# Attention sinks as a 257th column of negated masked rows, and differential maxima taken in pairs

## The chip, the cores and the metric

The kernel runs on one core of a Trainium2 chip. The metric is the device time of one execution in microseconds. All data is float32.

## What is computed

Two encoder layers over 256 tokens of width 1024. In each layer the normed input is projected, three groups of attention heads run on the result, their outputs are projected back and added, and a mixture of 32 experts (top 2 inside the top group of 8) follows. Only the attention maps matter for this change. There are 20 maps of 256 x 256 per layer: six of latent attention (MLA), six windowed ones with a sink logit (SWA), and eight of differential attention, which are used in pairs:

```python
# SWA: the sink is one more logit of the softmax, and its column is dropped
s = jnp.where(valid[None, :, None, None], s, -jnp.inf)
p = jax.nn.softmax(jnp.concatenate([s, sink_logit], axis=-1), axis=-1)[..., :-1]
# differential: two maps, one subtracted from the other with a learned factor
p = jax.nn.softmax(s.astype(jnp.float32) * scale, axis=-1)
attn = p[:, :, 0] - lam * p[:, :, 1]
```

## The kernel before

Tokens lie on the 128 partitions in two tiles (`TT = 2`). Each engine runs its own instruction stream, written out by hand; semaphores tie the streams together. A layer goes through these stages: input projection (TensorE, weights streamed in), low-rank projections and rotary embedding, the **map loop**, the output projection, the router, and the expert stage. In the expert stage 48 units of 2 MB per layer are streamed through a ring of ten buffers in on-chip memory. The loads of a layer's first units wait on `freed_attn`: buffers 0 to 4 may be filled when the keys of the differential heads (`dk`) begin to be turned (L637), buffer 5 when the output projection has begun its last bank (L666), buffers 6, 7 and 9 at the router's first matmul (L773), buffer 8 a little later (L780). Every later unit waits until TensorE has used up the unit that lay in its buffer.

The map loop is software-pipelined. All engines go through steps `t_`; step t begins map t, and later parts of earlier maps follow in the same step:

- TensorE (L682 on): scores of map t (L678; two maps at a time for SWA at even t, four at a time for differential at t = 12 and 16), parts of a waiting projection (`project_in(9, ...)`, L584), the transpose of unit t-3 (L709), the output product with the values (L737 for a pair of heads, L744 for a differential head), and from t = 12 on parts of the output projection (L663). A unit is a map of MLA or SWA, or a differential pair: unit 12 is maps 12 and 13, unit 13 is maps 14 and 15, and so on. At t = 10 it turns `dk` (L633).
- VectorE (L1169 on): the negated row maxima `nmax` of map t, then for map t-1 the reciprocal of the row sums (L1205) and the scaling of the probabilities (L1209). SWA maps first get the mask added, with the maximum taken along (L1178, written to `masked`), then the sum of the previous map gets its sink term (`add_sink`, L1166), and `nmax` is made from the maximum and the sink (L1184). At t = 1 and 9 a rotary product for `dk` is in this stream (L1095). Units 1, 3 and 5 of the transposes are copied out here (L1196).
- ScalarE (L936 on): the exponentials of map t with their row sums (L947), for SWA after `esink`, the exponential of the sink (L943); then the copy of the transpose of unit t-3 (L957) and the copy of a finished pair of heads (L961).
- GpSimd (L1041 on): the additions of the rotary embedding, `r` = 0 to 11. The last two, r = 10 and 11 (L1022, 256 columns), are for `dk` and wait for VectorE's rotary products of t = 1 and t = 9.

Order inside an engine is fixed by the code. Where an engine waits, all that is behind it in its stream waits too.

Of the kernel before, what the change touches and what calls it, by code (L numbers as in the profile page):

```python
# [10 lines left out]
ACT = mybir.ActivationFunctionType  # L11
AX = mybir.AxisListType.X

P = 128
D = 1024
T = 256
TT = T // P
# [158 lines left out]
def encoder_kernel(nc, const, x_in, w_in, w_up, w_out, w_units, final_norm, out):  # L176
    def sb(name, shape, dt=F32):
        return nc.alloc_sbuf_tensor(name, shape, dt)
# [52 lines left out]
    kro = sb("kro", [P, TT, ROPE])  # L231
    qTs = last[:, 2048:2816].rearrange("p (c t) -> p c t", c=3)
    kTs = last[:, 2816:3072]
    qTd = last[:, 3072:3584].rearrange("p (c t) -> p c t", c=2)
    kTd = last[:, 3584:4096].rearrange("p (c t) -> p c t", c=2)
# [36 lines left out]
    nmax = sb("nmax", [P, NMAPS, TT])  # L272
    rmax = sb("rmax", [P, NMAPS, TT])
    psum_ = sb("psum_", [P, NMAPS, TT])
    esink = sb("esink", [P, SWA_H, TT])
    rinv = sb("rinv", [P, NMAPS, TT])
# [36 lines left out]
    def table(dim, which, tt):  # L313
# [8 lines left out]
        "up_ps", "q_nope", "kv_sb", "krope_sb", "T_ps", "T_act", "T_dve", "lam_sum", "lam_exp",  # L322
        "score_ps", "nmax_ready", "prob_ready", "probT_ps", "probT_act", "probT_dve", "o_ps", "o_act", "o_dve",
        "dsq_ready", "drms_ready", "dnorm_ready", "oT_ps", "oT_dve", "scaled", "wout_ps", "x_mixed",
# [144 lines left out]
    with nc.Block() as block:  # L469
# [411 lines left out]
        def _(act):  # L881
# [11 lines left out]
            for l in range(L):  # L893
# [42 lines left out]
                for t_ in range(NMAPS + 3):  # L936
                    if t_ < NMAPS:
                        kind, n = MAPS[t_][4:6]
                        act.wait_ge(s["nmax_ready"], NMAPS * l + t_ + 1)
                        if t_ >= 4:  # L940
                            act.wait_ge(s["probT_ps"], NUNITS * l + unit_of(t_ - 4) + 1)
                        if kind == "swa":
                            act.activation(esink[:, n, :], nmax[:, t_, :], ACT.Exp,  # L943
                                           bias=sink[:, l, n:n + 1])
                        for qt in range(TT):
                            src = masked[t_ % 2][:, qt, :] if kind == "swa" else ps[:, t_ % 4, qt * T:(qt + 1) * T]
                            i = act.activation(prob[t_ % 4][:, qt, :], src, ACT.Exp, bias=nmax[:, t_, qt:qt + 1],  # L947
                                               accum_out=psum_[:, t_, qt:qt + 1])
                        i.then_inc(s["prob_ready"], 1)
# [51 lines left out]
        def _(pool):  # L1001
# [22 lines left out]
            for l in range(L):  # L1024
# [16 lines left out]
                for r in range(12):  # L1041
# [31 lines left out]
        def _(dve):  # L1073
# [46 lines left out]
            for l in range(L):  # L1120
# [42 lines left out]

                def add_sink(m):
                    dve.wait_ge(s["prob_ready"], NMAPS * l + m + 1)
                    dve.tensor_tensor(psum_[:, m, :], psum_[:, m, :], esink[:, MAPS[m][5], :], ALU.add)  # L1166


                for t_ in range(NMAPS + 5):  # L1169
                    if t_ < NMAPS:  # L1170
                        kind, n = MAPS[t_][4:6]
                        v = ps[:, t_ % 4, :].rearrange("p (t k) -> p t k", t=TT)
                        dve.wait_ge(s["score_ps"], NMAPS * l + t_ + 1)
                        if kind == "swa":
                            dve.wait_ge(s["prob_ready"], NMAPS * l + t_ - 1)
                            past(dve)
                            for qt in range(TT):
                                dve.tensor_tensor_reduce(masked[t_ % 2][:, qt, :], v[:, qt, :], mask[:, qt, :], 1.0, NEG, ALU.add, ALU.max,  # L1178
                                                         rmax[:, t_, qt:qt + 1])
# [18 lines left out]
                    if 0 <= m < NMAPS:  # L1198

                        kind, n = MAPS[m][4:6]  # L1200
                        dve.wait_ge(s["prob_ready"], NMAPS * l + m + 1)
                        if kind == "swa" and MAPS[t_][4] != "swa":
                            add_sink(m)
                            dve.drain()
                        i = dve.reciprocal(rinv[:, m, :], psum_[:, m, :])  # L1205
                        dve.drain()
                        if m < NPLAIN:
                            for qt in range(TT):
                                i = dve.tensor_scalar(prob[m % 4][:, qt, :], prob[m % 4][:, qt, :], rinv[:, m, qt:qt + 1],  # L1209
                                                      None, ALU.mult)  # L1210
                            i.then_inc(s["scaled"], 1)
                        elif n % 2 == 1:
                            dve.tensor_scalar(rinv[:, m, :], rinv[:, m, :], neglam[:, 0:1], None, ALU.mult)
                            p0, p1 = prob[(m - 1) % 4], prob[m % 4]
                            for qt in range(TT):
                                dve.tensor_scalar(p0[:, qt, :], p0[:, qt, :], rinv[:, m - 1, qt:qt + 1], None, ALU.mult)
                            dve.drain()
                            for qt in range(TT):
                                i = dve.scalar_tensor_tensor(out=p0[:, qt, :], in0=p1[:, qt, :], scalar=rinv[:, m, qt:qt + 1],
                                                             in1=p0[:, qt, :], op0=ALU.mult, op1=ALU.add)  # L1220
                            i.then_inc(s["scaled"], 1)
# [237 lines left out]
```

## Time and profile before

| | us |
|---|---|
| median of 3 runs | 744.83 |
| range of the runs | 744.15 to 745.65 |
| the profiled execution | 743.16 |
| its span in the profile | 741.4 |
| TensorE busy | 652.0 (88%) |
| VectorE busy | 203.9 (27%) |
| ScalarE busy | 130.8 (18%) |
| GpSimd busy | 34.8 (5%) |

The profiled execution is one run among several, and its own time is 1.67 us under the median. The span is the part between its first and last instruction. Busy times overlap between engines. In the profile's rows PE is TensorE, DVE is VectorE, ACT is ScalarE, POOL is GpSimd and SP is SyncE, which issues most transfers; "ring", "ms" and "shared" are on-chip memory, "banks" is the accumulator memory of TensorE. Times of rows are microseconds from the start of the span. The map loop of layer 0 lies between 74.7 and about 133 us, that of layer 1 between 437.3 and about 496 us.

### The profile page before, as it was taken

To read this page: it belongs to the slowest core of one execution; us is meant where nothing else is said; L and a number is where in the kernel's file an instruction comes from. 1 tells how busy PE (TensorE), PEld (TensorE's weight loads), DVE (VectorE), ACT (ScalarE), POOL (GpSimd) and SP (SyncE) were. 2 spreads that over 40 slices of the span, in tenths; PEclk is the share of its full clock that TensorE was granted. 3 is DMA by queue.
4 is the path that set the end of the run, shared out by engine and by line. 5 is a ranking of instruction groups with operands and counts; after the bars stand their busy time and mean duration, and the time that the engine had idled before them with its cause. 6 is when DMAs were issued, how large, how long until landed. Compare 5 with 4: busy or idle time off the path is not lost.

```text
span 741.4 us, 9437 instructions
## 1 busy us (share of the span) xinstructions
PE 652.0 (88%) x3622; PEld 344.4 (46%) x3622; DVE 203.9 (27%) x671; ACT 130.8 (18%) x375; POOL 34.8 (5%) x79
## 2 busy tenths in 40 slices
PE   6999988979999857867799998899799999999873
PEld 4566645456444322423255665455554443444321
DVE  2042674262111110100120447733511111102113
ACT  1023573002000000000102245710110001001001
POOL 1040000000000000000001300000000000000001
PEclk9999998989999998999999999999799999999998
DMA  9930058387999999999994000945899999999992
GB/s 372 427 128 1 0 206 362 113 331 322 430 427 428 428 427 429 427 426 429 423 428 189 1 1 0 390 190 208 348 400 428 429 428 427 425 428 428 426 429 118
DMA packets 18047, 234.57 MB, mean 316 GB/s; under 512 B 2000, under 2 KB 2128, under 8 KB 2768
## 3 DMA queue, kind: packets, MB, share of 16 engines
q1 hardware_dynamic: 17856, 233.87, 75.1%
q8 instruction: 29, 0.48, 0.3%
q14 instruction: 18, 0.15, 0.1%
q10 hardware_dynamic: 144, 0.07, 0.0%
HBM read 232.89 MB, written 1.05 MB: 316 GB/s over the span
## 4 chain that ended last, share of the span: by engine, by line
PE 68%; DMA 22%; DVE 5%; issue 1%; ACT 1%; POOLq 1%; DVEq 1%; SPq 0%; ACTq 0%
DMA ring<-expert_units_dram 21%; PE banks L584 15%; PE banks L807 12%; PE banks L663 8%; PE banks L821 7%; PE banks L551 6%; PE banks L834 6%; PE banks L678 2%; PE banks L614 2%; PE banks L709 2%; PE banks L621 1%; PE banks L737 1%; PE banks L541 1%; PE banks L744 1%; PE banks L571 1%
## 5 line engine op out<-in xcount | busy, mean ns | idle before, releaser
L807 PE MATMUL banks<-ring,shared 128*32 128x512 f32 (+1 forms) x1024 | 143.2, 623 | 24.7 <-DMA ring<-expert_units_dram 24.2
L584 PE MATMUL banks<-ring 128*128 128x384 f32 (+2 forms) x320 | 115.7, 514 | 2.1 <-DVE ring L1095 2.1
L807 PEld LDWEIGHTS banks<-ring,shared 128*32 128x32 f32 (+1 forms) x1024 | 38.6, 117 | 115.7 <-issue 74.5
L821 PE MATMUL banks<-ring,shared 128*32 128x512 f32 (+1 forms) x512 | 71.3, 607 | 20.1 <-DMA ring<-expert_units_dram 12.4
L584 PEld LDWEIGHTS banks<-ring 128*128 128x128 f32 x320 | 59.6, 190 | 46.7 <-issue 23.8
L1396 DVE SCALAR_TENSOR_TENSOR shared<-shared,cc,banks 128x256 f32<-128x256 f32 x19 | 9.1, 481 | 165.6 <-ACT shared L986 165.6
L663 PE MATMUL banks<-ring,shared 128*128 128x512 f32 x96 | 47.3, 636 | 0.4 <-ACT ring L947 0.4
L821 PEld LDWEIGHTS banks<-ring,shared 128*32 128x32 f32 (+1 forms) x512 | 19.3, 115 | 60.4 <-issue 35.1
L551 PEld LDWEIGHTS banks<-shared,x 128*128 128x128 f32 x320 | 40.5, 202 | 13.1 <-issue 11.5
L986 ACT ACTIVATE shared<-banks,slot_rs 128x256 f32<-128x256 f32 x19 | 9.0, 474 | 192.2 <-PE banks L807 192.1
L1356 DVE TENSOR_TENSOR shared<-banks,cst 128x512 f32<-128x512 f32 x36 | 24.9, 692 | 62.7 <-PE banks L551 62.3
L551 PE MATMUL banks<-shared,x 128*128 128x128 f32 x320 | 41.9, 288 | 0.0
L551 PEld LDWEIGHTS banks<-ms,x 128*128 128x128 f32 x256 | 30.7, 195 | 10.4 <-issue 10.4
L834 PE MATMUL banks<-shared,ms 128*128 128x512 f32 x64 | 31.5, 614 | 3.2 <-DVE shared L1409 1.8
L551 PE MATMUL banks<-ms,x 128*128 128x128 f32 x256 | 32.3, 281 | 0.0
L834 PE MATMUL banks<-shared 128*128 128x512 f32 x64 | 30.9, 606 | 0.0
L947 ACT ACTIVATE ring<-banks,nmax 128x256 f32<-128x256 f32 x56 | 26.1, 472 | 26.6 <-DVE nmax L1186 26.1
L1095 DVE SCALAR_TENSOR_TENSOR ring<-banks,rs,cst 128x256 f32<-128x256 f32 (+4 forms) x48 | 15.9, 393 | 51.6 <-ACT ring L902 45.4
L663 PEld LDWEIGHTS banks<-ring,shared 128*128 128x128 f32 x96 | 18.6, 206 | 19.2 <-issue 18.5
L991 ACT COPY shared<-banks 128x512 f32<-128x512 f32 x16 | 9.4, 585 | 92.2 <-PE banks L821 92.2
L1008 POOL TENSOR_SCALAR rs<-ssq 128x1 f32<-128x1 f32 x10 | 3.0, 298 | 479.1 <-ACT shared L887 457.8
L1186 DVE TENSOR_REDUCE nmax<-banks 128x2 f32<-128x512 f32 x28 | 19.2, 686 | 13.9 <-PE banks L678 13.7
(187 smaller groups left out, 609.6 us busy)
## 6 DMA issues: line engine op xcount, KB each, us to landing
ring<-expert_units_dram SPq DMA_DIRECT2D x96, 2048.0 KB, 26.0
ring<-in_w_in_dram SPq DMA_DIRECT2D x16, 1040.0 KB, 25.0
ring<-in_w_out_dram SPq DMA_DIRECT2D x4, 2048.0 KB, 31.4
ring<-in_w_up_dram SPq DMA_DIRECT2D x2, 1632.0 KB, 30.0
cst<-const_dram SPq DMA_DIRECT2D x1, 1116.5 KB, 22.7
x<-in_x_dram SPq DMA_DIRECT2D x2, 512.0 KB, 4.3
out_dram<-ring SPq DMA_DIRECT2D x2, 512.0 KB, 2.7
g_fin<-in_final_norm_dram SPq DMA_DIRECT2D x1, 512.0 KB, 33.9
```

Of the source, the lines that this page charges most:

```text
L551: mm = pe.matmul(ps[:, bank, (k - k0) * P:(k - k0 + 1) * P], x[:, tt, k * P:(k + 1) * P], pick[n % 2][:, tt, :], start=(tt == 0), stop=(tt ...
L584: mm = pe.matmul(ps[:, bank, 0:w], hT[:, k, tt * P:(tt + 1) * P], win[:, k, c0:c0 + w], start=(k == 0), stop=(k == KD - 1))
L614: mm = pe.matmul(ps[:, bank, 0:288], lowT[:, c, tt * P:(tt + 1) * P], wq[:, c, half * 288:(half + 1) * 288], start=(c == 0), stop=(c == 2))
L663: mm = pe.matmul(ps[:, WOUT_BANKS[j], :], o_chunk(k)[:, j // 2 * P:(j // 2 + 1) * P], wout[:, k, j % 2 * 512:(j % 2 + 1) * 512], start=(k ...
L678: mm = pe.matmul(ps[:, m % 4, qt * T:(qt + 1) * T], MAPS[m][0](qt), MAPS[m][1], start=True, stop=True)
L807: mm = pe.matmul(ps[r0:r0 + w, gu_bank(l, i, j // 2), :].rearrange("p (w f) -> p w f", w=2), hTg[i % 2][:, k, r0:r0 + w], unit_gu(n)[:, k ...
L821: mm = pe.matmul(ps[r0:r0 + w, 4 + half, :], hidT[which][:, c, r0:r0 + w], unit_down(6 * i + 4 + half)[:, 2 * which + j, c, :], start=(whi ...
L834: mm = pe.matmul(ps[:, 2 * tt + half, :], pickT[i % 2][:, tt * P:(tt + 1) * P], y_sb[:, half, :], start=False, stop=False, skip_group_chec ...
L947: i = act.activation(prob[t_ % 4][:, qt, :], src, ACT.Exp, bias=nmax[:, t_, qt:qt + 1], accum_out=psum_[:, t_, qt:qt + 1])
L1095: return dve.scalar_tensor_tensor(out=out_, in0=src, scalar=rs[:, tt:tt + 1], in1=cs, op0=ALU.mult, op1=ALU.mult)
L1186: i = dve.tensor_reduce(nmax[:, t_, :], v, AX, ALU.max, negate=True)
L1356: dve.tensor_tensor(hTg[n % 2][:, k0:k0 + 4, :], ps[:, bank, :].rearrange("p (k s) -> p k s", k=4), lay(g_ffn, l)[:, k0:k0 + 4].unsqueeze( ...
```

## The change

SWA maps: VectorE's masked rows are now negated (score plus mask, times -1), and instead of a maximum it takes a minimum that starts from the negated sink `nsink`, so that `nmax` is finished by that instruction. `masked` has 257 columns per row; GpSimd copies `nsink` into column 256 (new code behind the additions r = 10 and r = 11, for maps 6 to 8 and 9 to 11), and signals `sink_ready`. ScalarE waits for it and exponentiates 257 columns with scale -1, so that the row sum holds the sink term. `add_sink`, `esink`, `rmax` and the instruction L1184 are gone. The probabilities also get rows of 257 columns (the last one is not used for other maps), and several tiles move to other places in the ring's buffers 5 and 9.

Differential maps: VectorE takes the maxima of both maps of a pair at the even step, and scales the first map of a pair at the step after its exponential instead of together with the second.

```diff
-    masked = [ms[:, :, :], low[:, :, 256:512]]
+    masked = [side[:, 512 + 2 * TS * n:512 + 2 * TS * (n + 1)].rearrange("p (t k) -> p t k", t=TT) for n in range(2)]
...
-    prob = [hAf[:, 512 * n:512 * n + 512].rearrange("p (t k) -> p t k", t=TT) for n in range(4)]
+    prob = [last[:, 2 * TS * n:2 * TS * (n + 1)].rearrange("p (t k) -> p t k", t=TT) for n in range(4)]
...
# ScalarE
                         if kind == "swa":
-                            act.activation(esink[:, n, :], nmax[:, t_, :], ACT.Exp,
-                                           bias=sink[:, l, n:n + 1])
+                            act.wait_ge(s["sink_ready"], SWA_H * l + t_ - MLA_H + 1)
                         for qt in range(TT):
...
+                            if kind == "swa":
+                                i = act.activation(prob[t_ % 4][:, qt, :], masked[t_ % 2][:, qt, :], ACT.Exp, bias=nmax[:, t_, qt:qt + 1],
+                                                   scale=-1.0, accum_out=psum_[:, t_, qt:qt + 1])
...
# GpSimd
                     i.then_inc(s["rope_add"], 1)
+                    if r >= 10:
+
+                        for m in range(MLA_H + 3 * (r - 10), MLA_H + 3 * (r - 9)):
+                            n = MAPS[m][5]
+                            pool.wait_ge(s["prob_ready"], NMAPS * l + m - 1)
+                            pool.tensor_copy(masked[m % 2][:, :, T:TS], nsink[:, l, n:n + 1].unsqueeze(1).broadcast_to([P, TT, 1])).then_inc(
+                                s["sink_ready"], 1)
...
# VectorE
-                                dve.tensor_tensor_reduce(masked[t_ % 2][:, qt, :], v[:, qt, :], mask[:, qt, :], 1.0, NEG, ALU.add, ALU.max,
-                                                         rmax[:, t_, qt:qt + 1])
-                            if t_ - 1 >= 0 and MAPS[t_ - 1][4] == "swa":
-                                add_sink(t_ - 1)
-                            dve.drain()
-                            ns = nsink[:, l, n:n + 1]
-                            i = dve.tensor_scalar(nmax[:, t_, :], rmax[:, t_, :], -1.0, ns, ALU.mult, ALU.min)
-                        else:
+                                i = dve.tensor_tensor_reduce(masked[t_ % 2][:, qt, 0:T], v[:, qt, :], mask[:, qt, :], -1.0,
+                                                             nsink[:, l, n:n + 1], ALU.add, ALU.min, nmax[:, t_, qt:qt + 1])
+                        elif kind == "mla":
                             i = dve.tensor_reduce(nmax[:, t_, :], v, AX, ALU.max, negate=True)
-                        i.then_inc(s["nmax_ready"], 1)
+                        elif n % 2 == 0:
+                            for m in (t_, t_ + 1):
+                                dve.wait_ge(s["score_ps"], NMAPS * l + m + 1)
+                                dve.tensor_reduce(nmax[:, m, :], ps[:, m % 4, :].rearrange("p (t k) -> p t k", t=TT), AX, ALU.max,
+                                                  negate=True).then_inc(s["nmax_ready"], 1)
...
+                        elif n % 2 == 0:
+                            for qt in range(TT):
+                                dve.tensor_scalar(prob[m % 4][:, qt, 0:T], prob[m % 4][:, qt, 0:T], rinv[:, m, qt:qt + 1], None, ALU.mult)
+                        else:
```

How the streams read now. GpSimd, the end of the rotary additions of layer 0, before (L1022 is `add`, the last row shown is the next stage):

```order
L1022 TENSOR_TENSOR ring<-ring 128x256 [waits rope_mul] x2
L1022 TENSOR_TENSOR ring<-ring 128x3x32 [waits rope_mul] x4
L1022 TENSOR_TENSOR ring<-ring 128x256 [waits rope_mul] x2
L1008 TENSOR_SCALAR drs<-dssq 128x8 [waits dsq_ready]
L1010 TENSOR_TENSOR drs<-drs,nhalf 128x8
```

and the same place after the change (L1024 is `add`, L1066 the copy of the sink):

```order
L1024 TENSOR_TENSOR ring<-ring 128x256 [waits rope_mul] x2
L1024 TENSOR_TENSOR ring<-ring 128x3x32 [waits rope_mul] x4
L1024 TENSOR_TENSOR ring<-ring 128x256 [waits rope_mul]
L1066 COPY ring<-nsink 128x2 [waits prob_ready] x3
L1024 TENSOR_TENSOR ring<-ring 128x256 [waits rope_mul]
L1066 COPY ring<-nsink 128x2 [waits prob_ready] x3
```

The copies for maps 9 to 11 stand behind the last addition, r = 11.

ScalarE, steps 9 to 11 of layer 0, before (L957 and L961 are the copies of a transpose and of a pair of heads):

```order
L943 ACTIVATE esink<-nmax,cst 128x2 [waits probT_ps,nmax_ready]
L947 ACTIVATE ring,psum_<-ring,nmax 128x256 x2
L957 COPY ring<-banks 128x512 [waits o_ps,probT_ps]
L961 COPY shared<-banks 128x256 [waits o_ps]
L943 ACTIVATE esink<-nmax,cst 128x2 [waits probT_ps,nmax_ready]
L947 ACTIVATE ring,psum_<-ms,nmax 128x256 x2
L957 COPY ring<-banks 128x512 [waits o_ps,probT_ps]
```

and after (L946 exponentiates 257 columns, L959 and L963 are the two copies):

```order
L946 ACTIVATE ring,psum_<-ring,nmax 128x257 [waits sink_ready,probT_ps,nmax_ready]
L946 ACTIVATE ring,psum_<-ring,nmax 128x257
L959 COPY ring<-banks 128x512 [waits o_ps,probT_ps]
L963 COPY shared<-banks 128x256 [waits o_ps]
L946 ACTIVATE ring,psum_<-ring,nmax 128x257 [waits sink_ready,probT_ps,nmax_ready]
L946 ACTIVATE ring,psum_<-ring,nmax 128x257
L959 COPY ring<-banks 128x512 [waits o_ps,probT_ps]
```

Each exponential has `sink_ready` among its waits, and the copy of a transpose stands behind it.

VectorE, steps 16 to 18 of layer 0 (differential maps), before:

```order
L1186 TENSOR_REDUCE nmax<-banks 128x2 [waits score_ps]
L1205 RECIPROCAL rinv<-psum_ 128x2 [waits prob_ready]
L1213 TENSOR_SCALAR rinv<-rinv,neglam 128x2
L1216 TENSOR_SCALAR ring<-ring,rinv 128x256 x2
L1219 SCALAR_TENSOR_TENSOR ring<-ring,rinv 128x256 x2
L1186 TENSOR_REDUCE nmax<-banks 128x2 [waits score_ps]
L1205 RECIPROCAL rinv<-psum_ 128x2 [waits prob_ready]
L1232 COPY ring<-banks 128x2x64 [waits o_ps]
L1186 TENSOR_REDUCE nmax<-banks 128x2 [waits score_ps]
```

and after:

```order
L1190 TENSOR_REDUCE nmax<-banks 128x2 [waits score_ps] x2
L1208 RECIPROCAL rinv<-psum_ 128x2 [waits prob_ready]
L1211 TENSOR_SCALAR rinv<-rinv,neglam 128x2
L1224 SCALAR_TENSOR_TENSOR ring<-ring,rinv 128x256 x2
L1208 RECIPROCAL rinv<-psum_ 128x2 [waits prob_ready,score_ps]
L1220 TENSOR_SCALAR ring<-ring,rinv 128x256 x2
L1237 COPY ring<-banks 128x2x64 [waits o_ps]
L1190 TENSOR_REDUCE nmax<-banks 128x2 [waits score_ps] x2
```

The second maximum has moved ahead of the combination of the pair before, and the scaling of the first map (two instructions) has moved from before the combination of its own pair to the step before it. TensorE's stream is unchanged.

## Rows read from the trace of the kernel before

**Rows 1.** The page: the span in 40 slices (busy tenths of TensorE and of the transfers).

```profile
PE   6999988979999857867799998899799999999873
DMA  9930058387999999999994000945899999999992
```

**Rows 2.** Chain that ended last: start, length, what; layer 1's end.

```profile
686.85 35.48 DMA ring<-expert_units_dram
```

**Rows 3.** Waits of SyncE, which issues the loads: total, times, longest.

```profile
SPq L366 <- PE banks L807: 167.3, 43, 15.9
```

**Rows 4.** TensorE in time, layer 0, start and length; idle before, and its releaser.

```profile
100.32 0.66 PE L633 MATMUL banks<-cst,ring 128*128 128x128 f32 x4 [1.53 <-POOL ring L1022]
100.82 0.60 PE L709 MATMUL banks<-cst,ring 128*128 128x128 f32 x4
102.47 1.08 PE L737 MATMUL banks<-ring 128*64 128x256 f32 x8 [1.05 <-ACT ring L957]
103.78 1.15 PE L678 MATMUL banks<-ring 32*128 32x256 f32 x16 [0.23 <-ACT ring L947]
...
119.03 1.97 PE L744 MATMUL banks<-ring 128*128 128x64 f32 x8 [2.06 <-ACT ring L957]
...
121.64 5.51 PE L663 MATMUL banks<-ring,shared 128*128 128x512 f32 x8
...
128.28 3.60 PE L663 MATMUL banks<-ring,shared 128*128 128x512 f32 x8
```

**Rows 5.** VectorE and GpSimd in time, step 9 of layer 0.

```profile
97.32 0.16 DVE L1166 TENSOR_TENSOR psum_<-psum_,esink 128x2 f32<-128x2 f32 x1
...
97.69 0.16 DVE L1205 RECIPROCAL rinv<-psum_ 128x2 f32<-128x2 f32 x1
...
98.46 1.00 DVE L1095 SCALAR_TENSOR_TENSOR ring<-banks,rs,cst 128x256 f32<-128x256 f32 x3
...
99.54 0.73 POOL L1022 TENSOR_TENSOR ring<-ring 128x256 f32<-128x256 f32 x1 [19.61 <-DVE ring L1095]
```

**Rows 6.** GpSimd: its small operations nearest to the new copy, elsewhere in layer 0.

```profile
41.92 0.19 POOL L1034 TENSOR_SCALAR rsc<-rsc 128x2 f32<-128x2 f32 x1 [0.16 <-issue]
...
49.22 0.64 POOL L1064 COPY shared<-kro 128x192 f32<-128x192 f32 x2
```

**Rows 7.** ScalarE in time, steps 9 to 11 of layer 0.

```profile
98.03 0.50 ACT L947 ACTIVATE ring<-ring,nmax 128x256 f32<-128x256 f32 x1
...
99.01 0.56 ACT L957 COPY ring<-banks 128x512 f32<-128x512 f32 x1
99.48 0.36 ACT L961 COPY shared<-banks 128x256 f32<-128x256 f32 x1
```

**Rows 8.** VectorE and ScalarE in time, steps 16 to 18 of layer 0.

```profile
113.14 0.69 DVE L1186 TENSOR_REDUCE nmax<-banks 128x2 f32<-128x512 f32 x1 [2.20 <-PE banks L678]
...
116.56 0.29 DVE L1232 COPY ring<-banks 128x128 f32<-128x128 f32 x1 [0.20 <-PE banks L744]
116.77 0.68 DVE L1186 TENSOR_REDUCE nmax<-banks 128x2 f32<-128x512 f32 x1
...
118.40 0.58 ACT L957 COPY ring<-banks 128x512 f32<-128x512 f32 x1
```

**Rows 9.** TensorE in time, layer 1, behind the map loop's last wait.

```profile
481.69 1.10 PE L744 MATMUL banks<-ring 128*128 128x64 f32 x8 [2.06 <-ACT ring L957]
...
483.69 5.40 PE L663 MATMUL banks<-ring,shared 128*128 128x512 f32 x8 [0.45 <-ACT ring L947]
```

**Rows 10.** Stretches: length, busy us of PE, PEld, DVE, ACT, POOL; TensorE clock; DMA.

```profile
98.80:102.47 3.67, 1.10 (x9) 0.89 (x9) 3.44 (x19) 2.80 (x11) 0.73 (x1) 1.00 0.33 67
116.97:118.60 1.63, 0.00 (x0) 0.00 (x0) 1.48 (x6) 1.49 (x7) 0.00 (x0) 1.00 1.08 462
118.70:125.40 6.70, 6.37 (x17) 4.30 (x18) 3.28 (x11) 1.88 (x6) 0.00 (x0) 0.50 1.00 426
...
484.00:487.30 3.30, 3.30 (x5) 1.24 (x5) 1.54 (x5) 0.11 (x1) 0.00 (x0) 0.50 0.98 415
```

More of the change, by code:

```diff
@@ L231, in encoder_kernel @@
     kro = sb("kro", [P, TT, ROPE])
[L232 to L235, printed above, removed]
+    TS = T + 1
+    side = ring[:, 5 * UNIT + 2048:6 * UNIT]
+    qTs = last[:, 8 * TS:8 * TS + 768].rearrange("p (c t) -> p c t", c=3)
+    kTs = last[:, 8 * TS + 768:8 * TS + 1024]
+    qTd = last[:, 8 * TS + 1024:8 * TS + 1536].rearrange("p (c t) -> p c t", c=2)
+    kTd = side[:, 0:512].rearrange("p (c t) -> p c t", c=2)
     ms = sb("ms", [P, TT, T])
     msf = ms[:, :, :].rearrange("p t n -> p (t n)")
-    masked = [ms[:, :, :], low[:, :, 256:512]]
+    masked = [side[:, 512 + 2 * TS * n:512 + 2 * TS * (n + 1)].rearrange("p (t k) -> p t k", t=TT) for n in range(2)]
     pick = [f.rearrange("p (t s) -> p t s", t=TT) for f in (shared[:, 1024:1280], msf[:, 0:256])]
@@ L272, in encoder_kernel @@
     nmax = sb("nmax", [P, NMAPS, TT])
-    rmax = sb("rmax", [P, NMAPS, TT])
     psum_ = sb("psum_", [P, NMAPS, TT])
-    esink = sb("esink", [P, SWA_H, TT])
     rinv = sb("rinv", [P, NMAPS, TT])
@@ L322, in encoder_kernel @@
         "up_ps", "q_nope", "kv_sb", "krope_sb", "T_ps", "T_act", "T_dve", "lam_sum", "lam_exp",
-        "score_ps", "nmax_ready", "prob_ready", "probT_ps", "probT_act", "probT_dve", "o_ps", "o_act", "o_dve",
+        "score_ps", "sink_ready", "nmax_ready", "prob_ready", "probT_ps", "probT_act", "probT_dve", "o_ps", "o_act", "o_dve",
         "dsq_ready", "drms_ready", "dnorm_ready", "oT_ps", "oT_dve", "scaled", "wout_ps", "x_mixed",
@@ L942, in _ @@
                         if kind == "swa":
-                            act.activation(esink[:, n, :], nmax[:, t_, :], ACT.Exp,
-                                           bias=sink[:, l, n:n + 1])
+                            act.wait_ge(s["sink_ready"], SWA_H * l + t_ - MLA_H + 1)
                         for qt in range(TT):
-                            src = masked[t_ % 2][:, qt, :] if kind == "swa" else ps[:, t_ % 4, qt * T:(qt + 1) * T]
-                            i = act.activation(prob[t_ % 4][:, qt, :], src, ACT.Exp, bias=nmax[:, t_, qt:qt + 1],
-                                               accum_out=psum_[:, t_, qt:qt + 1])
+                            if kind == "swa":
+                                i = act.activation(prob[t_ % 4][:, qt, :], masked[t_ % 2][:, qt, :], ACT.Exp, bias=nmax[:, t_, qt:qt + 1],
+                                                   scale=-1.0, accum_out=psum_[:, t_, qt:qt + 1])
+                            else:
+                                i = act.activation(prob[t_ % 4][:, qt, 0:T], ps[:, t_ % 4, qt * T:(qt + 1) * T], ACT.Exp,
+                                                   bias=nmax[:, t_, qt:qt + 1], accum_out=psum_[:, t_, qt:qt + 1])
                         i.then_inc(s["prob_ready"], 1)
@@ L1162, in _ @@
                 dve.tensor_tensor(neglam[:, :], neglam[:, :], cst[:, l + O_LAM:l + O_LAM + 1], ALU.subtract)
-                def add_sink(m):
-                    dve.wait_ge(s["prob_ready"], NMAPS * l + m + 1)
-                    dve.tensor_tensor(psum_[:, m, :], psum_[:, m, :], esink[:, MAPS[m][5], :], ALU.add)
                 for t_ in range(NMAPS + 5):
@@ L1201, in _ @@
                         dve.wait_ge(s["prob_ready"], NMAPS * l + m + 1)
-                        if kind == "swa" and MAPS[t_][4] != "swa":
-                            add_sink(m)
+                        dve.reciprocal(rinv[:, m, :], psum_[:, m, :])
+                        dve.drain()
+                        if kind == "diff" and n % 2 == 1:
+                            dve.tensor_scalar(rinv[:, m, :], rinv[:, m, :], neglam[:, 0:1], None, ALU.mult)
                             dve.drain()
-                        i = dve.reciprocal(rinv[:, m, :], psum_[:, m, :])
-                        dve.drain()
                         if m < NPLAIN:
                             for qt in range(TT):
-                                i = dve.tensor_scalar(prob[m % 4][:, qt, :], prob[m % 4][:, qt, :], rinv[:, m, qt:qt + 1],
+                                i = dve.tensor_scalar(prob[m % 4][:, qt, 0:T], prob[m % 4][:, qt, 0:T], rinv[:, m, qt:qt + 1],
                                                       None, ALU.mult)
                             i.then_inc(s["scaled"], 1)
-                        elif n % 2 == 1:
-                            dve.tensor_scalar(rinv[:, m, :], rinv[:, m, :], neglam[:, 0:1], None, ALU.mult)
+                        elif n % 2 == 0:
+                            for qt in range(TT):
+                                dve.tensor_scalar(prob[m % 4][:, qt, 0:T], prob[m % 4][:, qt, 0:T], rinv[:, m, qt:qt + 1], None, ALU.mult)
+                        else:
                             p0, p1 = prob[(m - 1) % 4], prob[m % 4]
                             for qt in range(TT):
[L1216 to L1220, printed above, removed]
+                                i = dve.scalar_tensor_tensor(out=p0[:, qt, 0:T], in0=p1[:, qt, 0:T], scalar=rinv[:, m, qt:qt + 1],
+                                                             in1=p0[:, qt, 0:T], op0=ALU.mult, op1=ALU.add)
                             i.then_inc(s["scaled"], 1)
```

2 lines of the change are left out of this document (added).

## Prediction

> **What bounds the kernel now.** I read the page first. TensorE has nines nearly throughout, and the transfers stand at nines in both expert stages and at zero around the start of each map loop [rows 1]. Then the chain of work that ended last: layer 1's expert stage ends in 35.48 us of waiting for weights [rows 2], so its end is set by the transfer stream. The waits of SyncE say what starts that stream: 43 times it waits for the expert matmuls to free a buffer [rows 3]. The first such matmul comes behind the attention, and the loads into buffers 5 to 9 wait for the output projection and the router. So whatever the map loop gains or loses on TensorE's stream shifts buffers, loads and the end one for one, although the expert stages are bound by transfers. Only the loads of buffers 0 to 4 start at the turning of `dk`, and they do not set the end.
>
> Next, TensorE in time in the map loop. It is a chain with a few holes, and only these holes can shrink or grow: 1.53 us before `dk` is turned, on GpSimd's addition; 1.05 us before the output product of heads 6 and 7, on ScalarE's copy; 0.23 us before the scores of maps 12 to 15; 2.06 us before the product of unit 13 [rows 4]; in layer 1 another 0.45 us before the output projection goes on [rows 9]. Work of VectorE and ScalarE away from these holes costs nothing.
>
> **The sink, on VectorE.** `add_sink` and the making of `nmax` go. In step 9 they take the time from 97.32 to the reciprocal at 97.69, that is 0.37 us [rows 5]. The step starts where it did, since it hangs on the copy of unit 5, so the rotary product moves from 98.46 to 98.09, and GpSimd's addition from 99.54 to 99.17. It takes 0.73 us, so `dk` is turned at 99.95 instead of 100.32: the first hole shrinks from 1.53 to 1.16. The minimum that starts from `nsink` reads one more per-row operand than the old maximum. No row has that form; I take its time as unchanged. If it cost as much as the old small operation it replaces, the 0.37 would be gone at most, and if the operand is free nothing changes: 0 to +0.37 us.
>
> **The sink, on GpSimd.** This is the term that decides. The copy for map 9 stands behind the addition r = 11 in GpSimd's stream. That addition waits for VectorE's rotary product of step 9, and ends at 99.17 + 0.73 = 99.90. No row shows a copy of two values. The nearest are a two-value operation at 0.19 us and two copies of 192 columns at 0.64 us, 0.32 each [rows 6]. I take 0.20, as the size is that of the first; bounds 0.1 and 0.4. [...] So the exponentials of map 9 start at about 100.13, where they started at 98.03 [rows 7]: 2.1 us later. Maps 6 to 8 don't suffer: their copies stand before that addition and wait only for exponentials long finished. Maps 10 and 11 have theirs right behind map 9's.
>
> Behind map 9's exponentials on ScalarE stand the copy of unit 6, of heads 4 and 5, the exponentials of map 10, the copy of unit 7, and so on; TensorE waits for them. With the spacings of rows 7 (two exponentials 98.03 to 99.01 = 0.98, the copy 0.47 to its follower and 0.56 to its end, the small copy 0.36): copy of unit 6 at 101.11, done 101.67. TensorE's transpose of unit 8 needs it and moves from 100.82 to about 101.71, with a new hole of 1.1 us before it. Small copy at 101.58, exponentials of map 10 at 101.94, copy of unit 7 at 102.92, done 103.48. The output product of heads 6 and 7 moves from 102.47 to 103.52, +1.05 us, behind a hole of 1.2 us. The 0.23 us before the scores of maps 12 to 15 vanishes, as map 11's exponentials follow at 103.39 and end with the product. So these scores start **0.8 us later** than at 103.78. The removed `esink` operations lie before nmax-bound exponentials and are already counted by taking ScalarE's spacing without them. An exponential over 257 columns instead of 256 is one column in 0.49 us, nothing.
>
> **The pairs of maxima.** From 103.78 to 116.97 TensorE has no hole (the rows left out there in [rows 4] name no idle time), so an earlier maximum gains nothing there. The hole of 2.06 us hangs on the scores of maps 16 to 19, then VectorE's maximum of map 18 at 116.77, its exponentials, and ScalarE's copy at 118.40 [rows 8]. VectorE's new order is two maxima (2 x 0.60), reciprocal and factor (0.46), combination (0.80), reciprocal (0.23), scaling (0.53): from 113.14 this ends at 116.36. It then waits for TensorE as before, until 116.56. So the maximum of map 18 stays where it is, with 0.20 us of cover; without that cover the excess would go straight into the hole. What does gain is map 19: its maximum follows at once (117.37 instead of 119.23), its exponentials end about 1 us earlier, and layer 1's 0.45 us goes [rows 9]. In layer 0 that wait does not show. **Gain 0.45 us, once.**
>
> The moved tiles and rows of 257 columns are the same instructions of the same sizes; cost taken as nothing. TensorE's stream is unchanged.
>
> Sum so far: +0.8 and +0.8 - 0.45 = +1.15 us.
>
> **The clock.** Twice in the loops the granted clock falls to 1.2 GHz. After TensorE stopped at 116.97 it was still 2.4 GHz (1.00) up to 118.60, and at 0.50 from 118.70 to 125.40, though TensorE was busy again from 119.03; in layer 1 it was at 0.50 from 484.00 to 487.30 [rows 10]. Eight matmuls of the output projection take 5.51 instead of 3.60 us (+1.91), the product of unit 13 1.97 against 1.10 (+0.87), the transpose behind it about +0.4: 3.2 us in layer 0, and 5.40 against 3.60 = 1.8 us in layer 1 [rows 4, 9]. The stretch 98.80 to 102.47 had TensorE busy for 1.10 of 3.67 us and kept its clock [rows 10]. After the change that stretch becomes 98.79 to 103.52 with holes of 1.16, 1.1 and 1.2: 3.5 idle of 4.7 us, more idle in all and more of it in any part than in the stretch that kept its clock. (The Trainium skill, "TensorE: Matmul & The Clock Gate", Part 1, says the lower level is the default and activity is what releases it; by it this longer idle stretch loses the clock, without it the sum is the 1.15 us alone. The falls of rows 10 agree with it.) I expect a new fall in each layer around 102 to 104, just before thirteen microseconds without a hole, so that the loss is not hidden. Price: the mean of 3.2 and 1.8 is 2.5, less 0.4 for the part that falls into the holes: 2.1 per layer, **4.2 us**; bounds 1.3 and 3.4 per layer. The later falls stay, as the 2.06 us hole does.
>
> **Sum.** 743.16 (the profiled execution) + 1.15 + 4.2 = 748.5. The median of the runs shown is 1.67 above that execution. Part of that may be such a fall that some runs already have in the stretch 98.80 to 102.47, which the change would then not add again. I keep half, 0.8: **749.3 us**.
>
> **The rivals.**
> - No new fall. For: the stretch of 3.67 us with 2.58 idle kept the clock. Against: the new one has 0.9 us more idle, and is longer. 743.16 + 1.15 to 744.83 + 1.15: 744.3 to 746.0, no difference that can be told. A fall in one layer only gives 747.2.
> - Faster, by the late clock: the fall at 118.7 or at 484 no longer happens, since everything before the hole has moved and the 0.45 us behind it is gone. It decides from the point where TensorE's work around the 2.06 us hole is enough to hold the clock; that gives back 1.8 (layer 1) or 3.2 us (layer 0). Without a new fall: 743.16 + 1.15 - 1.8 or - 3.2 = 742.5 or 741.1. Against: the hole itself is not shorter.
> - The delay of map 9 isn't there: were the copies in time, the holes at 100.82 and 102.47 would shrink instead, by the 0.37 us of step 9 and the two `esink` in ScalarE's stream, up to 1.3 us per layer (1.05 + 0.23 at most): 743.16 - 2.6 - 0.45 = 740.1. The order of GpSimd's stream excludes it unless VectorE's rotary product came much earlier, and nothing moves it by more than 0.37.
> - Larger: the lower clock lasts 6.8 us in both layers, as at 118.7: 743.16 + 1.67 + 1.15 + 6.8 = 752.8.
>
> **How the numbers follow.** Fall in both layers 0.50 (749.3, with its own range 747 to 752.5), in one 0.12, none 0.23, faster by the late clock 0.10, the delay absent 0.02, larger 0.03. Bounds of the sink copy (-0.2 and +0.4 over both layers) and of the minimum (+0.7) lie inside. The range for 8 in 10 is 744.6 to 752.5. 0.2% (1.5 us) is about what a measurement of this kernel can tell from no change. Slower by more (over 746.3): 0.50 + 0.12 + 0.03 = 0.65. Within: 0.23, the case without a new fall. Faster (under 743.3): 0.10 + 0.02 = 0.12.
>
> **What would show it.** In the profile after: the exponentials of map 9 start about 100.1 and end their idle time on GpSimd; three holes of 1.1 to 1.2 us between 98.8 and 103.6; TensorE's clock at 0.50 from about 103 for 3 to 7 us, and again near 119; the hole before unit 13's product still about 2.06 us; no wait before the output projection at its end. Wrong would be: the clock at 1.00 from 103 to 117, or the copies of the sink much dearer than 0.4 us, or the maximum of map 18 later than unit 12's product allows.

## The result, and the profile after

The changed kernel takes 749.43 us (median of 16 runs, 745.78 to 751.19), the kernel before 745.31 us on the same chips (16 runs, 742.74 to 748.27). The ratio of the mean times is 1.0049, with a 95% interval of 1.0031 to 1.0067: slower by half a percent, about 4 us. The forecast was 749.3 us. The profiled execution of the changed kernel took 747.27 us, its span 745.4. Both kernels spread by some 5 us between executions, so single profiles are read for where time goes, and medians for how much.

First TensorE in time in layer 0's map loop, after; this answers to [rows 4]. Line numbers of TensorE's stream did not change.

```profile
101.26 0.66 PE L633 MATMUL banks<-cst,ring 128*128 128x128 f32 x4 [1.27 <-POOL ring L1024]
103.16 0.63 PE L709 MATMUL banks<-cst,ring 128*128 128x128 f32 x4 [1.24 <-ACT ring L959]
104.84 1.98 PE L737 MATMUL banks<-ring 128*64 128x256 f32 x8 [1.06 <-ACT ring L959]
106.75 2.09 PE L678 MATMUL banks<-ring 32*128 32x256 f32 x16
...
123.99 1.50 PE L744 MATMUL banks<-ring 128*128 128x64 f32 x8 [2.07 <-ACT ring L959]
...
126.13 4.50 PE L663 MATMUL banks<-ring,shared 128*128 128x512 f32 x8
130.47 1.00 PE L744 MATMUL banks<-ring 128*128 128x64 f32 x8
```

This execution's whole map loop starts 1.19 us later than the one of [rows 4], in the input projection, where nothing was changed; so distances are what to compare. There are three holes of 1.27, 1.24 and 1.06 us where there were 1.53, 1.05 and 0.23. The scores of maps 12 to 15 (L678) start 5.49 us after the turning of `dk` (L633) instead of 3.46. The rows L737 and L678 also last about twice as long as before: 1.98 and 2.09 us against 1.08 and 1.15.

GpSimd and ScalarE at the same place, after, answer to [rows 5] and [rows 7]:

```profile
90.64 0.19 POOL L1066 COPY ring<-nsink 128x2 f32<-128x2 f32 x1 [3.15 <-ACT ring L946]
100.48 0.73 POOL L1024 TENSOR_TENSOR ring<-ring 128x256 f32<-128x256 f32 x1 [9.65 <-DVE ring L1104]
101.15 0.31 POOL L1066 COPY ring<-nsink 128x2 f32<-128x2 f32 x2
```

```profile
101.45 0.51 ACT L946 ACTIVATE ring<-ring,nmax 128x257 f32<-128x257 f32 x1 [4.78 <-POOL ring L1066]
...
102.45 0.56 ACT L959 COPY ring<-banks 128x512 f32<-128x512 f32 x1
```

The sink copies for maps 6 to 8 (the last at 90.64) are early; those of maps 9 and 10 come in one go, right behind the addition. ScalarE stands still for 4.78 us before the exponentials of map 9, released by that copy.

VectorE's minimum and its accumulator read, first before (where it is a maximum without the sink), then after:

```profile
96.98 0.42 DVE L1178 CUSTOM_DVE_ANT_0 ring<-banks,cst 128x256 f32<-128x256 f32 x1
97.32 0.08 DVE L1178 DVE_READ_ACCUMULATOR2_ANT rmax<- 128x1 f32 x1
```

```profile
97.82 0.48 DVE L1183 CUSTOM_DVE_ANT_0 ring<-banks,cst,nsink 128x256 f32<-128x256 f32 x1
98.22 0.09 DVE L1183 DVE_READ_ACCUMULATOR2_ANT nmax<- 128x1 f32 x1
...
98.63 0.16 DVE L1208 RECIPROCAL rinv<-psum_ 128x2 f32<-128x2 f32 x1
```

Two such steps take 0.81 us from 97.82 to the reciprocal at 98.63; in the kernel before one of them takes 0.34, from 96.98 to 97.32. So the new form, with the sink as an operand, costs about 0.06 us more per instruction, 0.13 per map. No run parts the operand from the change of maximum to minimum.

In layer 1 the late hole and what follows, which answers to [rows 9], have no second wait and no slow matmuls:

```profile
487.36 1.10 PE L744 MATMUL banks<-ring 128*128 128x64 f32 x8 [2.07 <-ACT ring L959]
...
488.74 3.60 PE L663 MATMUL banks<-ring,shared 128*128 128x512 f32 x8
```

The end is still set by a wait for weights, as in [rows 2]:

```profile
689.72 36.74 DMA ring<-expert_units_dram
```

Last the clock, in stretches of both layers after (length, busy us of PE, PEld, DVE, ACT, POOL, then TensorE's granted clock and the transfers), as [rows 10]:

```profile
104.10:110.80 6.70, 5.96 (x30) 3.56 (x31) 3.22 (x11) 3.62 (x14) 0.00 (x0) 0.50 1.00 421
124.60:127.90 3.30, 3.30 (x12) 2.27 (x12) 1.98 (x7) 0.85 (x3) 0.00 (x0) 0.50 0.95 407
469.40:472.60 3.20, 2.98 (x20) 1.79 (x24) 0.91 (x4) 1.96 (x7) 0.00 (x0) 0.50 0.98 407
472.80:487.30 14.50, 12.43 (x80) 6.62 (x76) 11.16 (x33) 9.88 (x36) 0.00 (x0) 1.00 1.01 431
487.30:493.00 5.70, 5.64 (x28) 3.73 (x29) 2.56 (x10) 1.51 (x6) 0.00 (x0) 1.00 0.91 388
```

The clock is at 1.2 GHz (0.50) from 104 to 111 in layer 0 and at the same place in layer 1, where the kernel before had kept 2.4 GHz. The later fall is shorter in layer 0 (3.3 us instead of 6.7) and absent in layer 1.

### The profile page after: what moved, and what is told of

The parts are those of the page before. It is cut to its first block, busy times and chain, and to the rows that moved or that the text cites. A ratio compares the mean times of both kernels' runs of the same rounds, so it can differ in the third digit from the quotient of the medians.

```text
span 745.4 us, 9413 instructions
## 1 busy us (share of the span) xinstructions
PE 653.8 (88%) x3622; PEld 344.8 (46%) x3622; DVE 201.8 (27%) x647; ACT 128.0 (17%) x363; POOL 36.9 (5%) x91
## 3 DMA queue, kind: packets, MB, share of 16 engines
HBM read 232.89 MB, written 1.05 MB: 314 GB/s over the span
## 4 chain that ended last, share of the span: by engine, by line
PE 68%; DMA 22%; DVE 5%; ACT 2%; issue 1%; DVEq 1%; POOLq 1%; POOL 0%; SPq 0%; ACTq 0%
DMA ring<-expert_units_dram 21%; PE banks L584 15%; PE banks L807 12%; PE banks L663 7%; PE banks L821 7%; PE banks L551 6%; PE banks L834 6%; PE banks L678 2%; PE banks L737 2%; PE banks L614 2%; PE banks L709 1%; PE banks L621 1%; PE banks L541 1%; PE banks L571 1%; DVE shared L1361 1%
## 5 line engine op out<-in xcount | busy, mean ns | idle before, releaser
L663 PE MATMUL banks<-ring,shared 128*128 128x512 f32 x96 | 45.1, 611 | 0.0
L709 PE MATMUL banks<-cst,ring 128*128 128x128 f32 x128 | 20.3, 286 | 2.5 <-ACT ring L959 2.5
```

The lines of the kernel that those rows point to most:

```text
L663: mm = pe.matmul(ps[:, WOUT_BANKS[j], :], o_chunk(k)[:, j // 2 * P:(j // 2 + 1) * P], wout[:, k, j % 2 * 512:(j % 2 + 1) * 512], start=(k ...
L709: t = pe.transpose(ps[:, 4 + n_ % 2, kt * T + qt * P:kt * T + (qt + 1) * P], prob[unit_buf(n_)][:, qt, kt * P:(kt + 1) * P], ident)
```

## The experiments

Three theories stood against each other. Theory A: map 9's exponentials wait for GpSimd's last addition, and in the holes that this makes, TensorE loses its clock. Theory B: the new instructions are what costs (the dearer minimum, 257 columns, the moved tiles). Theory C puts the cost on the pairs of maxima. The ratios are to the kernel before, timed on the same chip.

**Sinks in time.** The copies of maps 9 and 10 stand before the addition:

```diff
-                        for m in range(MLA_H + 3 * (r - 10), MLA_H + 3 * (r - 9)):
+                        for m in range(6, 11) if r == 10 else range(11, 12):
```

Expected:

> The changed kernel with the sink copies of maps 9 and 10 moved ahead of GpSimd's last rotary addition; only map 11's stays behind it. Theory A (map 9's exponentials wait for that addition, and the clock falls in the holes this makes): the exponentials of map 9 start about 0.5 us after its nmax as before or sooner, TensorE's transpose of unit 8 has no hole, the scores of maps 12 to 15 come about 0.7 us earlier than in the kernel before instead of 0.9 us later, no new clock fall at about 103; time 1 to 3 us under the kernel before, near 743.4. Theory B (the instructions themselves cost it: the minimum with a sink operand, 257 columns, moved tiles): about as slow as the changed kernel, 749.

Measured: 742.69 us, ratio 0.9970 (0.9951 to 0.9989). ScalarE of this kernel:

```profile
97.72 0.51 ACT L946 ACTIVATE ring<-ring,nmax 128x257 f32<-128x257 f32 x1 [2.08 <-DVE nmax L1183]
```

Its wait is for `nmax` again, not for GpSimd. In layer 1 the scores of maps 12 to 15 start 2.70 us behind the turning of `dk` (3.46 in the kernel before). Everything that theory B blames is still in this kernel, and it is faster than the kernel before. What I had expected wrongly: its profiled execution did have a fall of the clock at 102 to 105.4 in layer 0, in holes of only 1.27 and 0.55 us. It had both late falls, too.

```profile
100.22 0.66 PE L633 MATMUL banks<-cst,ring 128*128 128x128 f32 x4 [1.27 <-POOL ring L1024]
...
101.86 1.92 PE L737 MATMUL banks<-ring 128*64 128x256 f32 x8 [0.55 <-ACT ring L959]
```

**The sink part alone, and the pairs alone.** One kernel has the sink code of the change and the differential code of before; the other has it the other way round, with this as its main edit:

```diff
-                        else:
+                        elif kind == "mla":
                             i = dve.tensor_reduce(nmax[:, t_, :], v, AX, ALU.max, negate=True)
-                        i.then_inc(s["nmax_ready"], 1)
+                        elif n % 2 == 0:
+                            for m in (t_, t_ + 1):
...
```

Expected of the sink part alone:

> The sink part of the change alone; maxima and scaling of the differential pairs as before. Theory A: the same holes of 1.1 to 1.3 us around the turning of dk and the same clock fall near 103 to 107; 4 to 5 us over the kernel before, about 0.5 us over the changed kernel because layer 1 keeps its 0.45 us wait. Theory C (the pairs of maxima are what costs): near the kernel before, 745.

Expected of the pairs alone:

> The differential pairs' part alone; sinks as before. Theory A: no change in the holes up to the scores of maps 16 to 19, the 2.06 us hole before unit 13's product unchanged, the 0.45 us wait of layer 1 gone: 0 to 0.5 us under the kernel before. Theory C: several us slower.

Measured: sink part 748.91 us, 1.0051 (1.0031 to 1.0071), with clock falls at 102.4 to 109.3 and 467.7 to 471.1; the loss is 3.7 us, a little under the 4 to 5 expected. Pairs 743.87 us, 0.9985 (0.9970 to 1.0001): no loss, a gain at the edge of what can be told. Theory C falls. In the pairs' execution the clock fell at 102.1 in layer 0, although its early holes are those of the kernel before. Another expectation missed too: in layer 1 the hole before unit 13's product grew,

```profile
482.98 1.10 PE L744 MATMUL banks<-ring 128*128 128x64 f32 x8 [2.30 <-ACT ring L957]
```

behind a pause of 0.43 us in VectorE's stream at 478.65. The 0.20 us of cover that the prediction counted there is thin.

**The wait alone, in the kernel before.**

```diff
+                        if t_ == 9:
+                            act.wait_ge(s["rope_add"], 12 * l + 12)
                         if kind == "swa":
                             act.activation(esink[:, n, :], nmax[:, t_, :], ACT.Exp,
```

Expected:

> The kernel before with one wait more: ScalarE begins map 9 only when GpSimd's last rotary addition is done. Nothing else of the change is in it. Theory A: map 9's exponentials start about 2.5 us later than before, the scores of maps 12 to 15 about 1.5 us later, the clock falls near 103 as in the changed kernel; 4 to 7 us over the kernel before. Theory B: under 3 us over it, and no clock fall there.

Measured: 752.17 us, 1.0101 (1.0083 to 1.0119). The kernel has none of the new instructions:

```profile
102.25 1.09 PE L709 MATMUL banks<-cst,ring 128*128 128x128 f32 x4 [1.29 <-ACT ring L959]
104.12 1.98 PE L737 MATMUL banks<-ring 128*64 128x256 f32 x8 [0.79 <-ACT ring L959]
```

```profile
101.70:108.40 6.70, 5.37 (x30) 3.15 (x31) 3.66 (x16) 4.44 (x15) 0.00 (x0) 0.50 0.95 369
470.30:473.60 3.30, 3.30 (x21) 1.99 (x24) 1.16 (x4) 2.03 (x7) 0.00 (x0) 0.50 1.04 439
```

The holes are nearly those of the changed kernel, and the two falls come at the same places. One wait makes the whole loss and more: the median lies 2.7 us above the changed kernel's, and by the ratios it is 3.9. This kernel lacks the gains of the pairs, and its scores of maps 12 to 15 start 5.73 us behind the turning of `dk` (5.49 in the changed kernel). Theory B falls.

**The holes filled.** To part delay from clock, TensorE gets matmuls whose result nobody reads, in the holes. They write a bank that is free at that time:

```diff
+                def fill(bank, count):
+
+                    for _ in range(count):
+                        pe.matmul(ps[:, bank, 0:T], ident, x[:, 0, 0:T], start=True, stop=True)
...
                     if t_ == 10:
+                        pe.wait_ge(s["nmax_ready"], NMAPS * l + 9)
+                        fill(0, 2)
                         pe.wait_ge(s["rope_add"], 12 * l + 12)
                         turn_qk(9)
+                        fill(0, 2)
+                    if t_ == 11:
+                        fill(0, 2)
...
+                    if g_ == 7:
+                        pe.wait_ge(*group_out(l, g_ - 1))
+                        fill(6, 4)
```

The last piece is for the late hole. First the changed kernel with the early pieces alone; expected:

> The changed kernel with idle TensorE work put into the three early holes: two matmuls of 256 columns (about 0.43 us each, result not used) before the turning of dk, two after it and two before the output product of heads 6 and 7. The wait of map 9 is as in the changed kernel. Theory A splits the loss into delay and clock: the holes shrink to under 0.5 us each, the starts of the transpose of unit 8 and of that product stay where they were, the clock stays at 1.00 from 100 to 118, and the time is 2.5 to 4.5 us under the changed kernel, near 746. If the delay alone were the loss: no faster than the changed kernel.

Measured: 747.67 us, 1.0025 (1.0003 to 1.0047). That is 1.8 us under the changed kernel, less than expected. The 12 runs lie in two groups, 742.46 to 743.13 (5) and 747.65 to 748.82 (7). The profiled execution is of the lower one (742.46 us). It has no early fall, but a late one in layer 1, where the eight matmuls behind unit 13's product take 4.64 us instead of 3.60. No execution of the upper group was profiled.

The kernel before with only the late piece; expected:

> The kernel before with four such matmuls in the hole of 2.06 us before unit 13's product, nothing else. If that hole is what makes the later clock fall (at 118.7 and 484 in the kernel before): those falls go, unit 13's product starts where it did, 1.5 to 4 us under the kernel before. Rival (the fall comes from what lies around it): no change.

Measured: 743.03 us, 0.9980 (0.9967 to 0.9994). The late falls are gone in the profile, unit 13's product starts where it did, and the gain of 1.4 us is just under the 1.5 expected. This execution had an early fall (103.4 to 106.8) in layer 0 instead.

Both, in the changed kernel and in the kernel before (there without the pair behind the turning of `dk`, where it has no hole). Expected:

> The changed kernel with all its holes filled with idle matmuls: the early ones (two before the turning of dk, two after it, two before the output product of heads 6 and 7) and the late one (four before unit 13's product). With the early ones alone the runs lay in two groups, 742.5 to 743.1 and 747.7 to 748.8. If the remaining 5 us between them are the late falls of the clock: one group only, near 742.3, from the 738.5 of the kernel with sinks in time and both filled plus twice the 1.9 us by which its scores of maps 12 to 15 come earlier. If something else makes the two groups: two groups still.

> The kernel before with its holes filled: two idle matmuls before the turning of dk, two before the output product of heads 6 and 7, four before unit 13's product. With no clock fall in either map loop, the changed kernel filled in the same way against this one shows the change's delay alone. Theory A: about 742, and the filled changed kernel 0 to 1 us over it, so most of the 4 us between the unfilled ones is clock. If the delay is the larger part: the filled changed kernel 2 us or more over it.

Measured: changed kernel filled 741.75 us, 0.9965 (0.9950 to 0.9979), 12 runs from 740.30 to 744.40 in one group; kernel before filled 742.02 us, 0.9963 (0.9949 to 0.9977). The clock in both map loops, first of the changed kernel filled, then of the kernel before filled:

```profile
96.00:127.00 31.00, 29.68 (x178) 18.38 (x179) 20.86 (x71) 17.02 (x58) 1.17 (x4) 1.00 0.82 337
459.00:490.00 31.00, 29.82 (x170) 17.95 (x169) 17.76 (x58) 17.02 (x58) 1.17 (x4) 1.00 0.83 340
```

```profile
96.00:127.00 31.00, 29.16 (x175) 17.95 (x176) 21.45 (x78) 18.03 (x62) 0.73 (x1) 1.00 0.82 337
459.00:490.00 31.00, 29.34 (x167) 17.54 (x166) 18.56 (x64) 16.83 (x58) 0.73 (x1) 1.00 0.82 340
```

With the clock held (at 2.4 GHz through both map loops), the change costs nothing that can be told (741.75 against 742.02), though its wait is all there. The two intervals leave a difference of about 1.5 us either way open, so of the 4 us most or all is clock. The two groups of the kernel with the early pieces alone are one group here. That speaks for the late falls as the cause of the upper one, but does not show it: the lower group's profile has a late fall itself, and the groups lie 5 us apart. Delay and gain at a held clock are in TensorE's rows, changed kernel filled first:

```profile
100.16 0.66 PE L633 MATMUL banks<-cst,ring 128*128 128x128 f32 x4 [0.41 <-POOL ring L1037]
...
104.77 1.15 PE L678 MATMUL banks<-ring 32*128 32x256 f32 x16
...
121.43 3.60 PE L663 MATMUL banks<-ring,shared 128*128 128x512 f32 x8
124.87 1.00 PE L757 MATMUL banks<-ring 128*128 128x64 f32 x8
```

```profile
100.44 0.66 PE L633 MATMUL banks<-cst,ring 128*128 128x128 f32 x4 [0.67 <-POOL ring L1034]
...
103.90 1.15 PE L678 MATMUL banks<-ring 32*128 32x256 f32 x16 [0.23 <-ACT ring L959]
...
121.14 3.70 PE L663 MATMUL banks<-ring,shared 128*128 128x512 f32 x8 [0.45 <-ACT ring L959]
124.68 1.00 PE L756 MATMUL banks<-ring 128*128 128x64 f32 x8
```

The scores of maps 12 to 15 come 0.87 us later (104.77 against 103.90), but unit 14's product only 0.19 us later (124.87 against 124.68), since the wait of 0.45 us and some more before the output projection is gone. Layer 1 has the same distances from the turning of `dk`: 4.61 and 3.46 us to the scores, 24.71 and 24.24 to unit 14's product.

**Better than both.** Sinks in time with the late piece, and with both (two before `dk`, one before the output product of heads 6 and 7, as its other holes are gone). Expected:

> The changed kernel with the sink copies of maps 9 and 10 in time and the late hole filled. If the two gains add: about 2.5 us (sinks in time) plus what the late filling gives alone, 739 to 740.

> As the one with the late hole filled, and two idle matmuls before the turning of dk and one before the output product of heads 6 and 7. No fall of the clock in either map loop; a further 1 us or so on average, since only some executions had the early fall: 738 to 739, and a narrower spread of the runs. If early falls play no part in the kernel with sinks in time: the same as without the early filling.

Measured: 739.22 us, 0.9930 (0.9906 to 0.9955), and 738.48 us, 0.9924 (0.9906 to 0.9943). Both beat both kernels; the two can't be told apart, and the spread of the second (737.83 to 742.34, 6 runs) was not narrower. In both profiles the clock was at 1.00 through the stretches 96 to 127 and 459 to 490. The profiled execution of the second is nevertheless its slowest run, 742.34 us. Its clock fell outside the map loops, in layer 0's expert stage, where TensorE has waits for weights: it was at 0.51 from 316.6 to 326.6 and at 0.50 from 347.6 to 357.6. So the falls in the map loops are not the whole of the spread, and filling them does not end it. The added pieces do no useful work; what they show is what the holes cost.

**A second look at the two kernels.** Expected of the changed one and of the one before:

> The changed kernel as it is, a second profiled execution. Theory A: early clock falls in both layers again (at 101 to 105 and some 363 us later). The late ones, 6.8 us less or absent in the first profiled execution, may come in another form; if the execution lies near 750 or above, I expect a late fall in both layers.

> The kernel before as it is, a second profiled execution. If its early holes sometimes lose the clock, as in the profiled executions of the pairs alone and of the sinks in time, a fall near 102 in one layer and a time of 745 or more; otherwise the late falls alone and a time near 743.

The changed kernel: 745.07 us in this one execution, early falls in both layers, one short late fall in layer 0. The kernel before: 745.19 us, with this (first layer 0's early place, then layer 1's loop up to the late hole):

```profile
102.10:108.70 6.60, 6.04 (x30) 3.56 (x31) 3.58 (x14) 3.88 (x13) 0.00 (x0) 0.50 0.92 375
...
438.00:484.00 46.00, 39.67 (x237) 24.30 (x235) 34.02 (x120) 28.98 (x104) 1.45 (x2) 1.00 0.41 170
```

So the kernel before can lose its clock at the early place too; the execution of [rows 10] did not. The changed kernel lost it there in both layers in both profiled executions.

## Why the prediction came out right, and which steps missed

- **What bounds the kernel.** Right in direction: the loops' losses reach the end, whose last stretch is again a wait for weights (36.74 us). "One for one" is more than single profiles show. From the turning of `dk` to unit 14's product, both layers together, the changed kernel takes 2.7 us more than the kernel before (0.5 of it because `dk` itself is turned 0.26 us sooner in each layer), and its span is 4.0 us longer; filling the kernel before saves 4.1 us there and 2.6 of the span; filling the changed kernel saves 5.9 us there and 6.7 of the span.
- **The wait.** Map 9's exponentials were to start 2.1 us later because of the order in GpSimd's stream. With the 1.19 us of this execution's late loop taken off, they start 2.23 us later (101.45 against 98.03), 0.97 us after GpSimd's addition began, with 4.78 us of idle time that ends on the copy of the sink. A copy by itself took 0.19 us where 0.20 was taken.
- **Its price.** The scores of maps 12 to 15 were to come 0.8 us later. At a held clock they come 0.87 us later.
- **The minimum with a sink operand** was taken at its old time: this term was wrong. It costs 0.06 us per instruction, and the first hole shrank to 1.27 us, not 1.16. It lay inside the bound of 0.37.
- **The pairs.** This term was too small. The gain was taken as 0.45 us once, since layer 0's wait was hidden in the first profile. At a held clock it is about 0.7 us in each layer (0.87 shrinks to 0.19). The hole of 2.06 us stayed, at 2.07, in the changed kernel, though not in every execution of the pairs alone (2.30 once). So the part of the sum without the clock was forecast as 1.15 us and came out as about 0.4 us by the traces (0.19 in each layer), and as no difference by the medians.
- **The clock.** A new fall in each layer was forecast, at 2.1 us each with bounds of 1.3 and 3.4. In the first profiled execution the stretch from the turning of `dk` to the scores of maps 12 to 15 grew by 2.03 us, of which 1.15 are delay at a held clock (104.77 - 100.16 against 103.90 - 100.44) and 0.88 clock; the stretch from there to unit 13's product grew by 1.99 us in layer 0 and by 0.59 in layer 1. That is 2.9 and 1.5 us of clock, mean 2.2. The price had been taken from the late falls as 3.2 and 1.8 us, less 0.4. Between unit 13's and unit 14's product the kernel before takes 7.97 and 7.23 us, and 5.53 at a held clock: those falls cost 2.4 and 1.7, as part of the 3.2 was hidden behind the wait of 0.45. The wait alone and the filled kernels show that the clock's falls are what costs. (The Trainium skill, "TensorE: Matmul & The Clock Gate", Part 1, says that activity releases the lower clock; the runs agree, down to activity that computes nothing: with the holes filled the granted clock stayed at 1.00.)
- **The late falls were to stay.** This step missed in what can be seen: both profiled executions of the changed kernel had a shorter one in layer 0 and none in layer 1, giving back clock of 0.8 us in layer 0 and 1.7 in layer 1. (From unit 13's to unit 14's product 7.97 us became 6.48, and 7.23 became 4.82; 0.7 of each is the gain of the pairs.) Those executions, 747.27 and 745.07 us, are below the median. The slower runs had more of the lower clock somewhere: over the whole span the mean granted clock was 0.948 to 0.955 in the 11 runs from 749.31 us up, and 0.959 to 0.964 in the 5 up to 747.27. That it was the late falls in full is likely, and not shown.
- **The share of the median.** Half of the 1.67 us between profiled execution and median was kept, on the guess that some runs of the kernel before already have the early fall. The second look found such an execution; how often it happens is not shown.
- **The rivals.** "No new fall" was right of neither profiled execution. "The delay is absent" was ruled out by the stream's order. "Faster, by the late clock" happened in part in both profiled executions and was outweighed.
- **What was luck.** The mechanism is as forecast, but the nearness of the number is only in part earned. In the first profiled execution the terms were +4.3 us of early clock, -2.5 of late clock and +0.4 of delay, so about 2.2 of the 4.0 us between the two spans; another 1.19 stood ahead of the first loop, where nothing was changed. The delay was forecast too dear, and the late clock was taken to give nothing back.

## What to carry to other kernels

A tiny instruction put behind an unrelated one in an engine's stream inherits all that one's waits: look at what stands ahead of it, and at when its consumer needs it. The price of a hole in TensorE's stream is not its length: here 0.9 us of delay per layer was mostly given back within the loop, and the clock it lost cost about 4 us. When small holes move the time by several times their sum, look at the granted clock first, and fill the holes with idle matmuls once to see how much of the time is clock.

## What I had not expected of the hardware

- The same program loses the clock at a place in some executions and not in others: the kernel before at 102 us, where TensorE had been busy for 1.10 of 3.67 us in an execution that kept it. So one profile of each kernel can't say how much the clock costs; the medians of the filled kernels could.
- With the clock held through both map loops, an execution still lost it for 10 us at a time in the expert stage, and was 4.5 us slower than the fastest of its kernel.
- Eight matmuls of the output projection took 3.60 us at 2.4 GHz and 5.51 with the lower clock for part of them; the clock held in the map loops alone brought the kernel before from 744.52 to 742.02 us on the same chip, ratio 0.9963.
